# Diagonal blocks of 32 tokens instead of 16 in the delta rule's inverse, their row steps split between VectorE and GpSimd

**Trace summary.** How to read it: one execution, slowest core, us unless ns; L and a number is a source line. 1 busy time by engine, 2 the same in 40 slices (tenths; PEclk the granted TensorE clock), 3 DMA queues, 4 the chain that set the end, 5 groups by cost and what they waited for, 6 DMA issues and landing times. The chain is left out here.

```text
span 2342.1 us, 24479 instructions
## 1 busy us (share of the span) xinstructions
PE 2170.9 (93%) x8320; PEld 1302.0 (56%) x8320; DVE 977.7 (42%) x2046; ACT 639.7 (27%) x1569; POOL 670.6 (29%) x961
## 2 busy tenths in 40 slices
PE   5999998788999999999987799999999889999987
PEld 4566665556676666667655544444444544444433
DVE  5443444465767667566644311102122512111116
ACT  3333342333444444444443210000000011111110
POOL 7203400044444545353544200110113112321110
PEclk9999999999999999999999799999999889999999
DMA  7302201111120202121112044310225168988835
GB/s 257 87 3 62 37 28 41 40 38 38 43 62 28 65 26 65 39 65 58 32 50 85 27 152 156 113 50 21 73 88 229 43 227 333 338 321 311 315 127 219
DMA packets 130689, 257.10 MB, mean 110 GB/s; under 512 B 70993, under 2 KB 92817, under 8 KB 116993
## 3 DMA queue, kind: packets, MB, share of 16 engines
q1 hardware_dynamic: 114032, 235.48, 29.4%
q0 software_dynamic: 16528, 20.00, 2.7%
HBM read 236.36 MB, written 37.92 MB: 117 GB/s over the span
## 5 line engine op out<-in xcount | busy, mean ns | idle before, releaser
L1058 PE MATMUL gdn_bank<-hT,w_head 128*128 128x347 f32 (+2 forms) x1408 | 482.7, 488 | 11.5 <-ACT arena L1273 5.1
L1058 PEld LDWEIGHTS gdn_bank<-hT,w_head 128*128 128x128 f32 x1408 | 258.7, 192 | 164.4 <-issue 57.6
L2461 PE MATMUL tail_bank<-arena 128*128 128x512 f32 x544 | 243.7, 601 | 2.2 <-DVE arena L2187 1.2
L2301 PE MATMUL tail_bank<-hT,arena 128*128 128x512 f32 x448 | 194.6, 592 | 0.0
L449 PE MATMUL front_bank<-hT,arena 128*128 128x347 f32 (+5 forms) x512 | 179.8, 497 | 0.0
L2461 PEld LDWEIGHTS tail_bank<-arena 128*128 128x128 f32 x544 | 102.4, 193 | 119.8 <-issue 119.8
L307 POOL DMA_DIRECT2D arena<-in_bias x192 | 101.5, 538 | 149.8 <-DVE arena L689 147.9
L2301 PEld LDWEIGHTS tail_bank<-hT,arena 128*128 128x128 f32 x448 | 84.8, 190 | 105.2 <-issue 105.0
L1473 DVE SCALAR_TENSOR_TENSOR arena<-arena,colv 128x1040 f32<-128x1040 f32 x96 | 129.4, 1348 | 2.0
L449 PEld LDWEIGHTS front_bank<-hT,arena 128*128 128x128 f32 x512 | 95.2, 194 | 57.4 <-issue 27.1
L2479 PE MATMUL tail_bank<-arena 128*128 128x512 f32 x272 | 122.5, 593 | 1.6 <-ACT arena L2581 1.6
(11 more groups left out here) (349 smaller groups left out, 3519.0 us busy)
## 6 DMA issues: line engine op xcount, KB each, us to landing
arena<-in_w_gate_up SPq DMA_DIRECT2D x34, 2048.0 KB, 8.6
arena<-in_w_down SPq DMA_DIRECT2D x34, 1024.0 KB, 11.9
w_head<-in_w_gdn SPq DMA_DIRECT2D x32, 512.0 KB, 4.2
arena<-in_w_merge SPq DMA_DIRECT2D x16, 1024.0 KB, 5.3
arena<-in_w_merge SPq DMA_DIRECT2D x16, 768.0 KB, 4.3
arena<-s_rows SPq DMA_DIRECT2D x8, 1024.0 KB, 6.9
arena<-s_rows SPq DMA_DIRECT2D x128, 64.0 KB, 3.5
arena<-s_y SPq DMA_DIRECT2D x8, 1024.0 KB, 11.8
```

Source lines behind the costliest of these rows:

```text
L1058: ins = pe.matmul(abank(n)[:, 0:hi - lo], w[:, ld % 2, c, :], hT[:, c, lo:hi], start=(c == 0), stop=(c == DC - 1))
L2301: ins = pe.matmul(bank[q][:, :], w_gate[:, DC * q + c, :], hT[:, c, META + HALF * k:META + HALF * k + HALF], start=(c == 0), stop=(c == DC ...
L2461: ins = pe.matmul(bank[2 + b % 2][:, :], xT[:, b % 2, c, :], w_up[b % RING][:, c, :], start=(c == 0), stop=(c == DC - 1))
```

**Timings so far.**

- time, median of 3 runs: 2348.95 us (2344.46 to 2350.42)
- profiled execution, its own time: 2343.88 us
- its span: 2342.1 us
- mean granted TensorE clock: 0.971
- PE busy: 2170.9 us (93%)
- VectorE (DVE) busy: 977.7 us (42%)
- ScalarE (ACT) busy: 639.7 us (27%)
- GpSimd (POOL) busy: 670.6 us (29%)

**Task.**

```python
def chunk_gated_delta(q, k, v, g, beta):
    ...
    decay = jnp.exp(jnp.where(tri, gc[..., :, None] - gc[..., None, :], -jnp.inf))
    kb = k * beta[..., None]
    m = jnp.where(strict, jnp.einsum('bhnid,bhnjd->bhnij', kb, k) * decay, 0.0)
    rhs = jnp.concatenate([v * beta[..., None], kb * jnp.exp(gc)[..., None]], axis=-1)
    sol = lax.linalg.triangular_solve(jnp.eye(C, dtype=q.dtype) + m, rhs, left_side=True,
                                      lower=True, unit_diagonal=True)
    u, w = sol[..., :dv], sol[..., dv:]
    a_qk = jnp.einsum('bhnid,bhnjd->bhnij', q, k) * decay
    ...
    def step(S, inp):
        u_c, w_c, a_c, qd_c, kd_c, gl_c = inp
        v_new = u_c - jnp.einsum('bhcd,bhde->bhce', w_c, S)
        o_c = jnp.einsum('bhcd,bhde->bhce', qd_c, S) + jnp.einsum('bhij,bhje->bhie', a_c, v_new)
        S = S * gl_c[..., None, None] + jnp.einsum('bhcd,bhce->bhde', kd_c, v_new)
        return S, o_c
```

**Change tried.** The blocks have 32 tokens (`BASE = 5`, `EDGE = 32`), so there are 32 of them for each direction, on 64 partitions in all, with 1024 elements each, and 31 row steps. Row steps 0 to 9 are done by VectorE in slots 6, 7 and 8, row steps 10 to 30 by GpSimd in slots 9 to 12. The level of products that joins blocks of 16 is gone; the other two are in slots 17 to 22. The solved blocks are sent in slot 13 instead of 10, fetched in 14 instead of 11, and spread in 16 instead of 13. The blocks, the systems and the solution lie in three larger buffers, those of `et`, `d_` and `ml`, and the mask of the first level is made in slots 15 and 16, after the solution has been sent.

```diff
-BASE = 4
+BASE = 5
 EDGE = 2 ** BASE
+NBK = P // EDGE
 NG = 4
...
             bias_load(sp, 1, 0)
             sp.wait_ge(betas_out, 32)
             for d in range(2):
-                sp.dma_start(keep["beta_block"][64 * d:64 * d + 64, :, :], betas[d, :, :].rearrange("h (k r) -> k h r", r=EDGE))\
+                sp.dma_start(keep["beta_block"][TT * NBK * d:TT * NBK * (d + 1), :, :], betas[d, :, :].rearrange("h (k r) -> k h r", r=EDGE))\
                     .then_inc(beta_in, 16)
             for p in range(NPAIR):
                 if p + 2 < NPAIR:
...
 
-        flat_d = d_[:, :, :].rearrange("p a t -> p (a t)")
-        EE = EDGE * EDGE
-        blocks, system, solved = flat_d[:, 0:EE], flat_d[:, EE:2 * EE], flat_d[:, 2 * EE:3 * EE]
-        update, own = flat_d[:, 3 * EE:3 * EE + 64], flat_d[:, 3 * EE + 64:3 * EE + 64 + TT * EDGE]
+        EE, NS = EDGE * EDGE, TT * NBK
+        blocks, system, solved = (a[:, :, :].rearrange("p a t -> p (a t)") for a in (et, d_, ml))
+        update = buf(A_OG0 - TT * EDGE, P, TT * EDGE)
+        own = update
+
+        UP = 2 * (LEVELS - BASE)
+        FT = UP + 2
+        START = 14 + 3 * (BASE - 4)
+        VROWS = 10
         square = lambda a: a.rearrange("p (j i) -> p j i", i=EDGE)
         scratch = io["y"].rearrange("n d -> (n d)")
-        blocks_dram, solved_dram = scratch[0:64 * EE], scratch[64 * EE:192 * EE]
+        blocks_dram, solved_dram = scratch[0:NS * EE], scratch[NS * EE:3 * NS * EE]
         SOLVE = 2 * EDGE + 3
         x_ = dd
         short = f_[0:64, :, :].rearrange("p a t -> p (a t)").rearrange("p (k h t) -> p k h t", k=2, t=64)
...
-        level_of = lambda t: ((t - 14) // 3 + BASE, (t - 14) % 3) if 14 <= t < 14 + 3 * (LEVELS - BASE) else (0, 0)
+        level_of = lambda t: ((t - START) // 3 + BASE, (t - START) % 3) if START <= t < START + 3 * (LEVELS - BASE) else (0, 0)
...
 
             def send_blocks(h):
                 sp.wait_ge(l_d, 2 * h + 2)
-                dst = blocks_dram.rearrange("(t b j i) -> b j t i", b=TT, j=EDGE, i=EDGE)
-                for b in range(TT):
+                dst = blocks_dram.rearrange("(t b j i) -> b j t i", b=NBK, j=EDGE, i=EDGE)
+                for b in range(NBK):
                     at = slice(EDGE * b, EDGE * b + EDGE)
                     sp.dma_start(dst[b, :, :, :], lt[at, :, at]).then_inc(blocks_out, 16)
 
             def fetch_blocks(h):
-                sp.wait_ge(blocks_out, 16 * TT * (h + 1))
+                sp.wait_ge(blocks_out, 16 * NBK * (h + 1))
                 if h:
-                    sp.wait_ge(xs, 6 * h)
+                    sp.wait_ge(pr, UP * h)
                 for d in range(2):
-                    sp.dma_start(blocks[64 * d:64 * d + 64, :], blocks_dram.rearrange("(p n) -> p n", n=EE)).then_inc(blocks_in, 16)
+                    sp.dma_start(blocks[NS * d:NS * d + NS, :], blocks_dram.rearrange("(p n) -> p n", n=EE)).then_inc(blocks_in, 16)
 
             def send_solved(h):
                 sp.wait_ge(solve, SOLVE * h + 2 * EDGE + 2)
                 dst = solved_dram.rearrange("(d p n) -> d p n", d=2, n=EE)
-                sp.dma_start(dst[0, :, :], solved[0:64, :]).then_inc(solved_out, 16)
-                sp.dma_start(dst[1, :, :], system[64:P, :]).then_inc(solved_out, 16)
+                sp.dma_start(dst[0, :, :], solved[0:NS, :]).then_inc(solved_out, 16)
+                sp.dma_start(dst[1, :, :], system[NS:2 * NS, :]).then_inc(solved_out, 16)
 
             def fetch_solved(h):
                 sp.wait_ge(solved_out, 32 * (h + 1))
-                back = solved_dram.rearrange("(e b i c) -> b i e c", b=TT, i=EDGE, c=EDGE)
-                for b in range(TT):
-                    sp.dma_start(blocks[EDGE * b:EDGE * b + EDGE, :].rearrange("p (e c) -> p e c", c=EDGE), back[b, :, :, :])\
+                back = solved_dram.rearrange("(e b i c) -> b i e c", b=NBK, i=EDGE, c=EDGE)
+                for b in range(NBK):
+                    sp.dma_start(blocks[EDGE * b:EDGE * b + EDGE, 0:2 * TT * EDGE].rearrange("p (e c) -> p e c", c=EDGE), back[b, :, :, :])\
                         .then_inc(solved_in, 16)
 
             def gate_weights(s):
...
                         send_blocks(i - 1)
                     if b and t == 4:
                         fetch_blocks(i - 1)
-                    if b and t == 10:
+                    if b and t == 13:
                         send_solved(i - 1)
-                    if b and t == 11:
+                    if b and t == 14:
                         fetch_solved(i - 1)
                     if i == GH and t == 2:
 
...
-                pe.wait_ge(ml_d, 6 * h + 2 * (k - BASE) + bt + 1)
-                pe.wait_ge(d_d, 6 * h + 2 * (k - BASE) + bt + 1)
+                pe.wait_ge(ml_d, UP * h + 2 * (k - BASE) + bt + 1)
+                pe.wait_ge(d_d, UP * h + 2 * (k - BASE) + bt + 1)
-                    pe.wait_ge(ft_up, 8 * h + 2 * (k - BASE) + bt + 1)
+                    pe.wait_ge(ft_up, FT * h + 2 * (k - BASE) + bt + 1)
...
             def system_of(h):
                 v.wait_ge(blocks_in, 32 * (h + 1))
                 beta = keep["beta_block"][:, h, :]
-                every = lambda a: a.unsqueeze(1).to_broadcast([64, EDGE, EDGE])
-
-                v.tensor_tensor(square(system[0:64, :]), square(blocks[0:64, :]), every(beta[0:64, :]), ALU.mult).then_inc(solve, 1)
-                v.tensor_tensor(square(system[64:P, :]), square(blocks[64:P, ::-1]), every(beta[64:P, ::-1]), ALU.mult).then_inc(solve, 1)
+                every = lambda a: a.unsqueeze(1).to_broadcast([NS, EDGE, EDGE])
+
+                v.tensor_tensor(square(system[0:NS, :]), square(blocks[0:NS, :]), every(beta[0:NS, :]), ALU.mult).then_inc(solve, 1)
+                v.tensor_tensor(square(system[NS:2 * NS, :]), square(blocks[NS:2 * NS, ::-1]), every(beta[NS:2 * NS, ::-1]), ALU.mult).then_inc(solve, 1)
+
+
+            def solve_rows(h, lo, hi):
+                for j in range(lo, hi):
+                    n = EDGE - 1 - j
+                    step = lambda m: v.wait_ge(solve, SOLVE * h + m)
+                    if j == 0:
+                        v.wait_ge(unit, 2 * h + 2)
+                    part = update[0:2 * NS, 0:n * (j + 1)].rearrange("p (i c) -> p i c", c=j + 1)
+                    step(2 + 2 * j)
+                    v.tensor_tensor(part, square(system)[0:2 * NS, j, j + 1:EDGE].unsqueeze(2).to_broadcast([2 * NS, n, j + 1]),
+                                    square(solved)[0:2 * NS, j, 0:j + 1].unsqueeze(1).to_broadcast([2 * NS, n, j + 1]), ALU.mult).then_inc(solve, 1)
+                    step(3 + 2 * j)
+                    below = square(solved)[0:2 * NS, j + 1:EDGE, 0:j + 1]
+                    v.tensor_tensor(below, below, part, ALU.subtract).then_inc(solve, 1)
 
             def turn_back(h):
                 v.wait_ge(solve, SOLVE * h + 2 * EDGE)
 
-                v.memset(solved[64:P, 0:EE:EDGE + 1], 0.0).then_inc(solve, 1)
+                v.memset(solved[NS:2 * NS, 0:EE:EDGE + 1], 0.0).then_inc(solve, 1)
                 v.wait_ge(solve, SOLVE * h + 2 * EDGE + 1)
-                v.tensor_copy(system[64:P, :], solved[64:P, ::-1]).then_inc(solve, 1)
+                v.tensor_copy(system[NS:2 * NS, :], solved[NS:2 * NS, ::-1]).then_inc(solve, 1)
 
             def spread_blocks(h):
-                v.wait_ge(solved_in, 16 * TT * (h + 1))
-                both = blocks.rearrange("p (d n) -> p d n", d=2)
+                v.wait_ge(solved_in, 16 * NBK * (h + 1))
+                both = blocks[:, 0:2 * TT * EDGE].rearrange("p (d n) -> p d n", d=2)
                 v.tensor_tensor(own, both[:, 0, :], both[:, 1, :], ALU.add).then_inc(solve, 1)
                 v.wait_ge(solve, SOLVE * h + SOLVE)
-                wide = [P, TT, TT, EDGE]
+                wide = [P, TT, NBK, EDGE]
                 v.tensor_tensor(f_[:, :, :].rearrange("p t (b c) -> p t b c", c=EDGE),
                                 own.rearrange("p (t c) -> p t c", c=EDGE).unsqueeze(2).to_broadcast(wide),
-                                C("own16").unsqueeze(1).unsqueeze(3).to_broadcast(wide), ALU.mult).then_inc(f_up, 2)
-                v.wait_ge(f_up, 6 * h + 2)
+                                C("own").unsqueeze(1).unsqueeze(3).to_broadcast(wide), ALU.mult).then_inc(f_up, 2)
+                v.wait_ge(f_up, UP * h + 2)
                 if h >= 2:
                     v.wait_ge(u_d, 16 * (h - 1))
                 v.transpose(ft[:, h % 2, :, :], f_[:, :, :]).then_inc(ft_up, 2)
...
 
             def level_up(h, k, bt):
                 bs = batch(bt)
-                v.wait_ge(pr, 6 * h + 2 * (k - BASE) + bt + 1)
+                v.wait_ge(pr, UP * h + 2 * (k - BASE) + bt + 1)
                 if k < LAST:
-                    v.wait_ge(f_up, 6 * h + 2 * (k - BASE) + bt + 1)
+                    v.wait_ge(f_up, UP * h + 2 * (k - BASE) + bt + 1)
                     v.tensor_tensor(f_[:, bs, :], f_[:, bs, :], quad(BP[bt]), ALU.subtract).then_inc(f_up, 1)
```

(80 more changed lines are left out.)

2 lines of the change are left out of this document (1 added, 1 removed).

**Outcome.** Slower: a run takes 5.3% more time than it did.

The kernel got slower: 2469.35 us (median of 4 runs, 2467.08 to 2477.29) against 2347.31 us (2344.46 to 2350.42) before; the ratio is 1.0533, 95% interval 1.0514 to 1.0551. The profiled execution took 2477.29 us, the longest of the four, and the profiled one before 2343.88 us, so the two traces lie 133.4 us apart and the medians 122.0.

A forecast was written before the change was run, and what follows sets the result against it. The longer solve chain was to overrun its slots and stop the scan, then TensorE: 31 to 33 us less 13.5 us a head, about 7.5 times 19, 142 us more, giving 2490 us, range 2425 to 2540.

The forecast's parts named there:

- The stall: Per head in the delta rule's rounds: 31 to 33 us more chain less 13.5 us of slots, 18 to 20 us.
- GpSimd's steps at 33 us: In the solve, 42 GpSimd operations averaging 194 elements, 0.53 + 0.25 us each, take 33 us.
- 14 us until GpSimd may start: Ahead of GpSimd's steps, VectorE's 20 operations and scaling take about 8 us, about 14 us with the convolutions.
- The way back: Return of the solved blocks through memory: 9.9 us before, stays near that or grows by 1.
- this growth: Chain per head: solve 47 us instead of 16, with the way back 31 to 33 us more.
- the three slots of about 4.5 us: Slots freed per head by the level taken out, giving the longer chain 13.5 us.
- "No room is left": VectorE already waited 4.39 us for the last row step and 1.46 us for the returned blocks, so no slack.
- The first head "in part", seven in full: Over the eight heads' solves: seven full stalls and part of the first, about 7.5 times 19, 142 us.
- The level's worth: In each head's solve, 16 matmuls less at 278 ns each, under 4.4 us of TensorE.
- The other side of the forecast: TensorE's work in slots 9 to 16 hides the chain: about 5 us a head off, 2310 us; faster had 0.08.

**Why the prediction was right, and which of its terms were off.**

The main cause: GpSimd's 21 row steps of the larger blocks, 32.0 us in one dependent chain, do not fit behind the other work of a round. With them a round took 124.5 us, without them 109.5 us, and the whole kernel 2469 against 2344 us; with all 31 steps on GpSimd a round took 128.0 us and the kernel 2500 us. The bill of a round, each part from a kernel that leaves it out (all row steps left out, then only those of GpSimd, so that the larger blocks are not or only partly solved):

| | us a round |
|---|---|
| before | 108.4 |
| one level of products less, larger blocks moved and scaled | -5.1 |
| row steps 0 to 9 by VectorE | +6.2 |
| row steps 10 to 30 by GpSimd | +15.0 |
| after | 124.5 |

**The forecast as a whole** was 2490 us, slower, with a range of 2425 to 2540; measured were 2469.35 us. The direction and the mechanism, a chain that overruns its slots, held. The stall was 16.1 us a round and not 18 to 20; how the loss spreads over the heads and through which wait it first shows it had partly wrong.

**GpSimd's steps at 33 us.** They were worked out from 0.53 us for an operation of 45 elements, with all that comes between, and 1.7 ns for each element more (the two durations behind that price, 0.21 us for 15 elements and 0.29 for 64, give 1.6). Measured: 32.0 us. The element price held at four times the size: 31 elements took 0.23 us and 256 took 0.62 us, 1.73 ns an element.

**14 us until GpSimd may start.** Measured: 14.0 us from the start of the scaling to its first step; the ten steps of VectorE with the convolutions and scan work between them took 11.1 us of it (1084.34 to 1095.46).

**The way back.** The way back through memory, from the last row step to the returned blocks, was put at 9.9 us or 1 more and took 8.8 us. From the start of the scaling to the last row step the chain went from 16.8 (998.02 to 1014.84) to 46.0 us (1081.53 to 1127.51), 29 us more where the forecast had 31. From scaling to return it grew from 26.8 to 54.7 us, by 27.9 us and not by 31 to 33. The term of the sum that was mis-sized is this growth, by 3 to 5 us: 1 us because the old chain was counted from the end of its scaling (998.9) and the new one with the scaling, 1 us in GpSimd's steps, and 1 to 2 us in the way back; the forecast's upper end of 33 is also 1 us above what its own terms give (47 less 16, and 1). Less the 13.5 us of the three slots of about 4.5 us that the change gives the chain, 14.4 us should stay, and 16.1 were measured on average; the 1.7 us between them no run explains.

**"No room is left" on VectorE.** The prediction saw the stop coming through VectorE, which waits for the last row step before it goes on with the scan. In the trace TensorE stopped earlier, for 9.64 us in slot 14, at masked tiles that GpSimd makes in slot 12 behind row steps 10 to 24. Made ahead of the steps, they no longer stopped TensorE, and it waited 14.50 us in slot 15 for VectorE instead: let go 63.5 us into the round instead of 63.1, with 125.8 us a round. So the step missed one wait, and the wait that it named is the one that sets the end.

**The first head "in part", seven in full.** The forecast added 7.5 shares of 19 us, 142 us. By the medians the kernel lost 122.0 us, which is 7.6 shares of 16.1, so its total was too high by the size of a share. The spread over the heads it had wrong. The first head's solve has no scan beside it, yet from its scaling to the next clearing of the solution's buffer the kernel took 95.8 us (473.7 to 569.5) against 83.0 before (471.0 to 554.0): 12.8 us more, 0.8 of a full share where half was assumed. With GpSimd's steps left out the same stretch took 80.8 us (469.0 to 549.8), so the steps cost 15.0 us there, as much as in a full round. The last head's round and what follows it, up to the end of the delta rule, took 20.9 us more. These stretches come from the two profiled executions, which lie 11.4 us further apart than the medians; where that difference arises no run shows, so whether 7.6 or 8 shares are the right count stays open, and that the assumed count came so close is in part luck.

**The level's worth**, put under 4.4 us of TensorE's time, came out as 5.1 us a round. The 4.4 were 16 matmuls at 278 ns (4.45 us), but 278 ns is the length of one instruction, a level has 32 of them, and their lengths overlap: they take two times 1.95 us. So two errors met in a figure near the 3.9 us of the matmuls, by luck. The other side of the forecast, 2310 us if TensorE's work hid the chain, is close to what could be won: with no row step at all the kernel took 2299.81 us. But VectorE's ten steps alone use it up: without GpSimd's part the kernel took 2343.95 us, a ratio of 0.9994 (0.9982 to 1.0007) to the one before. With VectorE's ten steps as they are, a still faster GpSimd part could at best have broken even.

**What the prediction did not speak of: TensorE's clock.** In a full round it was granted at 0.93 of full speed, 1.00 before; after the long wait it ran at 0.50, the 1.2 GHz level of the two, and the 8 matmul instructions of half a projection took 3.78 us instead of 2.60. The Trainium skill (TensorE: Matmul & The Clock Gate, Part 1: The HAM clock gate) says that the clock depends on how busy the array has been, and this trace agrees: the low stretches lie behind the waits. It looked like a second cause. TensorE waits 4.19 us in slot 9, for the state that VectorE updates between its row steps, and 9.64 in slot 14. Matmuls put into these two waits brought the clock to 0.99 and the projection behind slot 14 to 2.60 us, and a round took 125.2 us: the time won was waited away again in slot 15. What ran slowly there had room.

Two places had none, by the traces. Behind the last wait of the round, in slot 15, the same half projection took 3.70 us with GpSimd's steps and 2.50 without them, and from that slot's start to the next clearing it was 61.4 us against 59.7: some 1.7 of the 15.0 us of GpSimd's steps. And where only VectorE's ten steps were left, the projection behind slot 9 took 4.83 us, against 2.50 without them (2.33 of their 6.2 us), with no later wait to take it up. Both are read from the timelines; neither was tested by a run that fills just this wait.

**What to carry to other kernels.**

Doubling the size of blocks that are solved by substitution doubles the dependent steps, and each partition in use goes through eight times the elements (680 in all row steps together for each of the two operations before, 5456 after) on half as many partitions, for one level of products saved: price the chain against the slots that it gets before counting what the faster engine gains. Where engines run their slots in order, ask at which moment TensorE is let go and not which wait it meets: a wait that is taken away may come back whole one phase later. And a low granted clock behind a wait is worth a fix only where nothing behind it waits again: here behind slot 15, not behind slots 9 and 14.

**What the runs showed of the hardware.**

The number of partitions did not matter to GpSimd: the two operations of a row step of 60 elements took 0.28 and 0.29 us on 64 partitions, 0.29 and 0.31 us on 128, so the larger blocks, on half the partitions, get nothing for the partitions left idle.

GpSimd and VectorE hold each other up, in both directions. A subtraction of 252 elements took GpSimd 0.67 us alone and 1.56 us while VectorE's convolutions ran; VectorE's copy of the solution took 0.68 us in the kernel without GpSimd's row steps and 2.27 us where GpSimd was making tiles at that moment. In these rows VectorE was idle at 1101.34 and in a convolution from 1108.61 and another operation from 1110.07 on. The rows of the kernel after:

```profile
1101.34 0.67 POOL L1750 TENSOR_TENSOR arena<-arena 64x252 f32<-64x252 f32 x1
...
1109.12 1.56 POOL L1750 TENSOR_TENSOR arena<-arena 64x252 f32<-64x252 f32 x1
...
1127.72 2.27 DVE L1587 COPY arena<-arena 32x1024 f32<-32x1024 f32 x1
1127.75 0.87 POOL L1768 TENSOR_TENSOR arena<-arena 128x128 f32<-128x128 f32 x2
```

and of the kernel without GpSimd's row steps:

```profile
1035.33 0.68 DVE L1587 COPY arena<-arena 32x1024 f32<-32x1024 f32 x1
```

The Trainium skill (GPSIMD Engine Reference, 8. Key points) says that the two share their SBUF interfaces, with contention for VectorE's instructions that read two SBUF inputs or run in a 2-port mode. The convolution's operations read two such inputs, and the trace agrees. The same section calls VectorE structurally about twice as fast for elementwise work; here an element costs GpSimd 1.73 ns and VectorE (0.38 - 0.18) / (220 - 31) = 1.06 ns, so 1.6 times, and for operations of this size the measured figure is the one to use.
